# One semaphore for each pair of weight loads, the first gated values split inside the last group, and bank copies moved ahead of a split

## The edit

Each pair of second-phase weight loads counts on a semaphore of its own (eleven instead of six), and a split of such a block waits for its pair alone. In the last group fewer second-phase blocks are split ahead (two instead of three by the end), and the first unit of gated values is split there instead of after the group. At the start of the second latent product the four copies from bank to bank stand ahead of the next weight split and of the split of a gated unit.

```diff
-        w_in, g_in, x_half_in, strip_in = wide_in[0:6], raw_in, late_in[0:2], x_tile_in + wide_in
+        w_in, g_in, x_half_in, strip_in = wide_in + x_tile_in[0:3], raw_in, late_in[0:2], x_tile_in + wide_in
...
-        STRIP_LOADS = [2, 2, 2] + [2 + LATE_UNITS // 4] * 2 + [NEARLY + n for n in (4, 4, 3, 4, 4, 3, 0, 0)]
+        STRIP_LOADS = [4, 4, 4] + [2 + LATE_UNITS // 4] * 2 + [NEARLY + 2] * 8
...
         def ahead(f, s):
             end = BLOCKS * f + s + RING_N
-            return min(end, E2 + max(0, s - 4)) if f == NF - 1 else end
+            return min(end, E2 + (0, 0, 0, 0, 0, 0, 1, 2)[s]) if f == NF - 1 else end
...
             def w_load(n):
                 h, i = divmod(n, STEPS)
-                grp = (0, 0, 0, 0, 1, 1, 1, 1, 2, 2, 2)[i] + 3 * h
                 dst = wr[:, 2 * h:2 * h + 2, i, :]
-                sp.dma_start(dst, w1out[...]).then_inc(w_in[grp], 16)
+                sp.dma_start(dst, w1out[...]).then_inc(w_in[n // 2], 16)
...
   ScalarE, blocks_to:
                         n = (b - E2) // 2
-                        h, i = divmod(n, STEPS)
-                        act.wait_ge(w_in[min(i // 4, 2) + 3 * h], W_BEFORE + (64, 64, 48)[min(i // 4, 2)])
+                        act.wait_ge(w_in[n // 2], W_BEFORE + 32)
...
   ScalarE, last group (f == NF - 1), before the wait for its eighth block:
                     act.activation(vec_row[:, :], ps[0:NVEC * KD, BANK_A, TURN_AT:TURN_AT + P], ACT.Copy).then_inc(vec_copied, 1)
+                    gated_hi(0)
...
   ScalarE, after the groups:
-            gated_hi(0)
             for m in range(2 * NF):
                 blocks_to(E2 + m + RING_N)
...
   ScalarE, latent products:
             for n in range(7 * STEPS):
                 q, i = divmod(n, STEPS)
                 v = G_CTX + G_PER * q + i // 2
+                if q == 1 and i == 0:
+                    act.wait_ge(c_root, 1)
+                    for tt in range(4):
+                        act.wait_ge(*((x_turned, 2 * NKT + 4 + tt + 1) if tt < 3 else (used, E2P + STEPS)))
+                        act.activation(ps[:, tt, :], ps[:, 4 + tt, :], ACT.Copy).then_inc(y_out, 1)
                 blocks_to(min(E2P + n + RING_N, END2))
                 if i % 2 == 0 and v + 2 < UNITS:
                     gated_hi(v + 2)
...
-                if q == 1 and i == 0:
-                    (the same four copies)
...
   VectorE, last group:
                 blocks_to(ahead(f, 7))
+                if f == NF - 1:
+                    gated_lo(0)
 
                 dve.wait_ge(used, b + 8)
...
   VectorE, after the groups:
             sums_of(STEPS - 1)
-            gated_lo(0)
             for m in range(2 * NF):
```

More of the change, by code:

```diff
@@ L606, in w_load @@
                 h, i = divmod(n, STEPS)
-                grp = (0, 0, 0, 0, 1, 1, 1, 1, 2, 2, 2)[i] + 3 * h
                 dst = wr[:, 2 * h:2 * h + 2, i, :]
-                sp.dma_start(dst, w1out[:, 2 * i + h, :].rearrange("p (z n) -> p z n", z=2)).then_inc(w_in[grp], 16)
+                sp.dma_start(dst, w1out[:, 2 * i + h, :].rearrange("p (z n) -> p z n", z=2)).then_inc(w_in[n // 2], 16)
             def g_load(v):
@@ L1299, in _, with gated_hi @@
             act.activation(opH[S4][:, :, :], xf[1][0][:, :, :], ACT.Copy).then_inc(op_hi, 4)
+            def gated_hi(v):
+                act.wait_ge(g_in[v % 2], G_BEFORE + 16 * (v // 2 + 1))
+                if v >= 3:
+                    act.wait_ge(used, unit_end(v - 3))
+                elif v == 0:
+                    act.wait_ge(late_set, 2 * (NMOD - NEARLY))
+                elif v == 1:
+                    act.wait_ge(lo_set, E2)
+                else:
+                    act.wait_ge(g_saved[0], 32 * STEPS)
+                    act.wait_ge(g_saved[1], 48 * STEPS)
+                    act.wait_ge(gs_made, 4 * STEPS)
+                n = unit_size(v) * (CTX if v < G_CTX else NT)
+                act.activation(gH[v % 3][:, 0:n], g_raw[v % 2][:, 0:n], ACT.Copy).then_inc(g_hi_set, 1)
             for f in range(NF):
@@ L1819, in sums_of, with gated_lo @@
                 dve.tensor_tensor(gs[2][:, :], g[1][:, 0:NT], gs[1][:, :], ALU.add).then_inc(gs_made, 1)
+            def gated_lo(v):
+                dve.wait_ge(g_hi_set, v + 1)
+                n = unit_size(v) * (CTX if v < G_CTX else NT)
+                dve.tensor_tensor(gL[v % 3][:, 0:n], g_raw[v % 2][:, 0:n], gH[v % 3][:, 0:n].bitcast(F32), ALU.subtract).then_inc(g_lo_set, 1)
             for f in range(NF):
```

## The program it belongs to

```python
def swiglu(h, w_in, w_out):
    hu = h @ w_in
    a, u = hu[..., :D_FF], hu[..., D_FF:]        # D_FF = 2816
    return (jax.nn.silu(a) * u) @ w_out

def macaron_ffn(x, mod, base, g, w_in, w_out):
    h = adaln_norm(x, g, mod, base)
    return x + 0.5 * mod_vec(mod, base + 2) * swiglu(h, w_in, w_out)
...
    x = macaron_ffn(x, mod_lat, 0, g_ffn1[layer], w_ffn1_in[layer], w_ffn1_out[layer])
    ctx = macaron_ffn(ctx, mod_ctx, 0, g_ffn1[layer], w_ffn1_in[layer], w_ffn1_out[layer])
```

## Baseline

| what | value |
|---|---|
| median of 3 runs | 1282.74 us (1281.86 to 1295.98) |
| the profiled execution: its time | 1282.75 us |
| its span on the slowest core (core 1) | 1280.3 us |
| spans of the 8 cores | 1265.5 to 1280.3 us |
| PE busy | 1198.8 us (94%) |
| DVE / ACT busy | 873.7 us (68%) / 565.5 us (44%) |
| mean granted TensorE clock, core 1 | 0.975 |
| PE's wait for `vecs` (L876), cores 1, 2, 4, 6 | 4.0, 1.1, 1.2, 3.8 us |
| PE's wait for `gL` at the start of the second phase, cores 1, 2, 4, 6 | 7.6 us each |
| PE's wait for the bank copies (L1439), cores 1, 2, 4, 6 | 2.3 us each |
| first and last issue of a second-phase weight load, core 1 | 639.2 and 691.3 us |

### Its profile

The page is one execution under the profiler, slowest core; times in us unless marked ns, Lnnn a source line. Parts: engine busy times, 40 slices in busy tenths (PEclk is TensorE's granted clock), DMA queues, the critical chain, the costliest instruction groups (busy, mean ns, idle before and its releaser), DMA issues.

```text
span 1280.3 us, 16643 instructions; the slowest of 8 cores (1265.5 to 1280.3 us)
## 1 busy us (share of the span) xinstructions
PE 1198.8 (94%) x6354; PEld 1009.1 (79%) x6354; DVE 873.7 (68%) x1265; ACT 565.5 (44%) x890; POOL 49.9 (4%) x36
## 2 busy tenths in 40 slices
PE   5969999999999999999969999999999989988997
PEld 2458888888888888888859978888888977866775
DVE  3866666756667566666635786886678657888776
ACT  5753233323333332332324553443457345667565
POOL 0000000000000000000000011221030000000000
PEclk9979999999999999999989999999999988998999
DMA  8732334423344455644288232444425533469994
GB/s 262 238 97 88 112 116 129 151 87 124 105 149 130 119 157 148 206 152 132 95 271 272 71 94 87 127 137 138 125 91 183 166 98 99 133 215 324 282 323 170
DMA packets 129810, 198.57 MB, mean 155 GB/s; under 512 B 8486, under 2 KB 64932, under 8 KB 129476
## 3 DMA queue, kind: packets, MB, share of 16 engines
q1 hardware_dynamic: 129460, 196.90, 49.1%
q0 software_dynamic: 272, 0.61, 0.1%
HBM read 172.82 MB, written 24.66 MB: 154 GB/s over the span
## 4 chain that ended last, share of the span: by engine, by line
PE 77%; DVE 8%; DMA 8%; ACT 3%; issue 2%; SPq 2%; POOL 0%; DVEq 0%; ACTq 0%; POOLq 0%
PE ps L757 24%; PE ps L758 23%; PE ps L759 23%; DMA strip<-in_w_ffn_out_dram 4%; DVE wlo L1931 2%; DMA x_in<-in_ctx_dram 1%; PE ps L818 1%; PE ps L765 1%; PE ps L1070 1%; ACT whi L1388 1%; DMA wr<-in_w_ffn_out_dram 1%; SPq L527 1%; DMA late_w<-in_w_ada_dram 1%; SPq L516 0%; DVE wL L1665 0%
## 5 line engine op out<-in xcount | busy, mean ns | idle before, releaser
L757 PE MATMUL ps<-opH,wH 128*128 128x512 f32 x616 | 246.4, 400 | 9.8 <-issue 9.2
L758 PE MATMUL ps<-opL,wH 128*128 128x512 f32 x616 | 244.7, 397 | 0.0
L759 PE MATMUL ps<-opH,wL 128*128 128x512 f32 x616 | 244.6, 397 | 0.0
L1931 DVE TENSOR_TENSOR wlo<-strip,whi 128x1024 fp32r<-128x1024 f32 x118 | 142.6, 1238 | 33.7 <-ACT whi L1388 33.0
L1388 ACT ACTIVATE whi<-strip 128x1024 fp32r<-128x1024 f32 x118 | 123.5, 1057 | 49.1 <-PE ps L759 19.7
L757 PEld LDWEIGHTS ps<-opH,wH 128*128 128x128 f32 x616 | 116.6, 189 | 35.1 <-issue 9.7
L1665 DVE TENSOR_TENSOR wL<-wr,wH 128x512 fp32r<-128x512 f32 x121 | 87.6, 727 | 79.3 <-ACT wH L1252 78.2
L1252 ACT ACTIVATE wH<-wr 128x512 fp32r<-128x512 f32 x121 | 75.9, 630 | 148.7 <-PE ps L759 142.6
L759 PEld LDWEIGHTS ps<-opH,wL 128*128 128x128 f32 x616 | 116.7, 189 | 28.0
L758 PEld LDWEIGHTS ps<-opL,wH 128*128 128x128 f32 x616 | 116.8, 190 | 24.3
L757 PE MATMUL ps<-wH,gH 128*128 128x512 f32 x308 | 121.2, 394 | 2.3 <-ACT ps L1439 2.3
(11 more groups left out here) (320 smaller groups left out, 2281.7 us busy)
## 6 DMA issues: line engine op xcount, KB each, us to landing
late_w<-in_w_ada_dram SPq DMA_DIRECT2D x112, 256.0 KB, 4.9
strip<-in_w_ffn_in_dram SPq DMA_DIRECT2D x44, 512.0 KB, 14.2
g_raw<-g_scr SPq DMA_DIRECT2D x35, 512.0 KB, 3.6
strip<-in_w_in_dram SPq DMA_DIRECT2D x32, 512.0 KB, 4.0
ra<-in_w_ffn_in_dram SPq DMA_DIRECT2D x22, 512.0 KB, 5.9
ru<-in_w_ffn_in_dram SPq DMA_DIRECT2D x22, 512.0 KB, 7.4
g_scr<-gs SPq DMA_DIRECT2D x44, 256.0 KB, 6.3
wr<-in_w_ffn_out_dram SPq DMA_DIRECT2D x22, 512.0 KB, 9.2
```

The lines of the kernel that those rows point to most:

```text
L757: pe.matmul(out, lh, rh, start=start, stop=False, skip_group_check=shared)
L758: pe.matmul(out, lh, rl, start=False, stop=False, skip_group_check=shared)
L759: return pe.matmul(out, ll, rh, start=False, stop=stop, skip_group_check=shared)
L1931: dve.tensor_tensor(slo[split_of(p)[0]][:, :], strip[raw_of(p)[0]][:, :], shi[split_of(p)[0]][:, :].bitcast(F32), ALU.subtract).then_inc(s ...
```

## Measured

The edit saved 1.1% of the run time.

The changed kernel takes 1268.25 us as the median of 20 runs (1262.81 to 1397.45). The ratio to the kernel before is 0.9885, 95% interval 0.985 to 0.9919: 14.7 us of 1282.74 (10.4 to 19.2), which is clear of the noise and less than 2%. The kernel before, in 20 runs beside it, has a median of 1296.2 us (1278.18 to 1410.3), since in many executions (the profiled one of the last experiment, on cores 4 and 5, among them) one die of four cores runs at a lower clock; the ratio, the number to use, and the means of spans over several executions leave those out.

The account below looks back on a forecast made before the run. Where the change acts, TensorE was taken as the bound. On core 1, 4.0 + 7.1 + 2.3 + 5.1 = 18.5 us gained, less 1.5 us for returning waits, gave 1266 us, range 1261 to 1274 us.

Parts of the forecast that it names:

- the three stops: TensorE's idle times on core 1: 4.0 us for the vectors, 7.6 us between the phases, 2.3 us for bank copies.
- The sum for core 1, 18.5 us: Gain on core 1: 4.0 + 7.1 + 2.3 + 5.1 us; 15 to 16 us on cores with the short first stop.
- First stop, for the vectors: Before the first second-phase block's split, ScalarE awaits four loads, vectors come late; TensorE's 4.0 us idle would go.
- Second stop, for the gated unit: Between the phases, TensorE idles 7.6 us for the first gated values' low part; 0.5 us would be left.
- Third stop, for the bank copies: TensorE idles 2.3 us for the bank copies; three would run in the preceding step, so this would go.
- The term for the clock: After each stop the granted clock falls; without the stops 1.7 + 1.7 + 1.7 us would return.
- 1.5 us taken off: Deducted from the gain, since something would return as waits for weights or as a later transfer.
- The strongest way to the other side: Second-phase weights arrive too late for an earlier TensorE, long strip transfers at the end come no earlier; nothing kept: 1285 us.

Follow-up runs that it names:

- the last experiment: The changed kernel itself run once more, nothing undone, against the kernel before: ratio 0.9864 (0.9802 to 0.9925), median 1273.97 us.

## Looking back

### Why the prediction was right or wrong

The main cause of the measured outcome is that TensorE no longer stops between the last group of the first phase and the second phase. It used to wait 7.6 us there until VectorE had made the low part of the first gated unit, and then ran at half clock for 3.5 us. Moving that split into the last group gained 9.2 us of the 16.6 us that the three stops gave (the stop for the vectors 3.9 us and that for the bank copies 3.6 us); with this split alone put back the ratio rose from 0.9885 to 0.9951, which is 8.5 us, and TensorE waited 8.2 us again.

- **Forecast 16.7 us, measured 14.7 us (10.4 to 19.2).** The forecast of 1266 us was taken from the 1282.74 us of three runs, and 0.9885 of that is 1268.0 us. The step that failed is the base. The kernel before has a median of 1296.2 us over 20 runs, 13.5 us above the base, and 0.9885 of that is 1281 us, outside the range of 1261 to 1274 us; the median of the changed kernel's own 20 runs, 1268.25 us, lies inside it. Three runs could not carry a range in absolute time as narrow as 13 us; a range for the ratio would have said what the trace supports.
- **The sum for core 1, 18.5 us, held; as a sum for the kernel it was too high.** The trace of core 1 shows 18.8 us across the three stops (5.8, 8.8 and 4.2 us), and the mean of the cores is 16.6 us. This term was mis-sized by 1.9 us. The time is that of the slowest core, and which core that is changes: core 1 before, core 5 after. The forecast did say 15 to 16 us for cores with a short first stop, but took the larger number, and on cores 2, 4 and 7 even that was too high: 13.4 to 13.6 us, since their clock had not fallen after the two short stops.
- **First stop, for the vectors (a term of 4.0 us plus 1.7 us of clock).** Right in mechanism and on core 1. As a mean it is 3.9 us. The forecast took the stop as smaller on the other cores; on cores 3 and 5 it was longer, 5.0 and 5.1 us. It named two causes of the gain, the semaphores and the smaller number of blocks ahead. The second was not needed: with only the semaphores put back TensorE still waited 2.7 to 3.3 us on four cores, and with only the number put back it did not wait at all. The number has an effect while the loads are counted in groups: with both put back all eight cores waited, 0.8 to 4.0 us.
- **Second stop, for the gated unit (7.1 us plus 1.7 us).** Right: 8.8 us on core 1. The forecast left 0.5 us of the wait over, and 0.4 us is there, but the reason given, that VectorE must first end the group's last products, is half of it. With the larger number of blocks split ahead, as before, no wait is left: the change made this one itself.
- **Third stop, for the bank copies (2.3 us plus 1.7 us).** Right on core 1 (4.2 us). On cores 2, 4 and 7 it gave 2.5 to 2.6 us, because the clock had not fallen there. The term for the clock was taken from one core's row and holds on five of eight.
- **1.5 us taken off, since something would come back "as waits for weights" or "as a later transfer".** The first is wrong for the second-phase weights: with the DMA engines at 0.99 from 662 to 700 us on core 1 and loads that took 13.6 us in place of 9.2 us, TensorE waited for none of them. The second fits what the traces show: between the third stop and the last matmul the changed kernel lost 2.0 us of its lead against the one profiled execution of the kernel before, all of it in the last stage, where on core 5, the slowest, the chain that ended last runs through transfers of weight strips of 14.9 us each. That the size came out near is luck, as the forecast took it from no row. A loss of 1.4 to 3.0 us stands also in kernels with one part undone, which had a lead of 6.4 to 18.0 us, so it does not grow with the lead, and how much of it belongs to the change stays open.
- **The strongest way to the other side, weights too late and nothing kept, did not happen.** With the split of the gated unit put back, TensorE was some 10 us later at 660 us than in the changed kernel and 11.1 us later at the last matmul, so an earlier TensorE carries nearly all of its lead through the transfers of weight strips in the last stage.

### What to carry to other kernels

Where an engine stops between two stages, list what its first instruction of the new stage needs and ask which of it could have been made in the idle time of the old stage: here 1.2 us of VectorE's work, placed behind 6.3 us of other work, cost TensorE 7.6 us. A counter shared by several loads makes the first user wait for the last load; a counter for what one user needs let the first split start about 5 us earlier on core 1, and no trace here shows a cost of it. Undo the parts of a combined change one by one: of the four edits here one, the lower number of blocks ahead, brought nothing beside the semaphores and made a wait of 0.4 us. It would have looked useful if tried alone: with the loads still counted in groups it was worth 1.2 us across the first stop.

### What the runs showed of the hardware

The same idle time had two prices. After the stop of 2.3 us for the bank copies TensorE's granted clock fell to half on cores 0, 1, 3, 5 and 6 of the kernel before, and the stop cost 4.2 us; on cores 2, 4 and 7 it stayed at 1.00, and the stop cost 2.5 to 2.6 us. Two stretches of core 2 before, with the stop near the end of the first:

```profile
756.00:762.00 6.00, 3.84 (x17) 2.84 (x16) 5.13 (x6) 3.64 (x6) 0.00 (x0) 1.00 0.44 115
762.00:768.00 6.00, 5.86 (x26) 4.88 (x27) 4.29 (x7) 2.14 (x5) 0.00 (x0) 1.00 0.42 150
```

It is no property of the core: with the bank copies put back core 0 kept its clock (the stop cost 1.6 us less than before) and core 2 lost it (1.6 us more). The Trainium skill, TensorE: Matmul & The Clock Gate, section "What's actually happening", says that the gate knows two rates, set by how busy TensorE has just been, and that the window it looks at runs freely, so that the point of change depends on where in it the work falls. The traces agree with this: the rows show 0.50 and 1.00 (values between are means over a stretch that holds both), and equal stops ended either way. That the place in the window decides is not shown here. A forecast should take such a term as a range, here 0.2 to 1.9 us for a stop of 2.3 us. A longer stop can go either way too: with the semaphores and the number of blocks ahead put back, the stop for the vectors of 3.6 us on core 3 left the clock at 1.00 and cost 3.8 us, and that of 3.8 us on core 1 was followed by 5.3 us at a mean of 0.55 and cost 6.6 us.

The loads that the first split needs landed at different times on different cores: with the group semaphores put back, the split came late enough to stop TensorE on the odd cores and on none of the even ones. In the kernel before, the stop was 5.0 and 5.1 us on cores 3 and 5 and 1.1 and 1.2 us on cores 2 and 4, but 3.8 us on core 6 and 0.8 us on core 7, so odd and even is not the whole of it. Why is open.
